# An opening stage that loads, makes the first modulation and norms together; norm's scale and shift carried into the first projection

### What is the reference?

```python
xs = x_sample + grid_pos_embed(rows, D_MODEL).astype(x_sample.dtype)
xp = x_prompt
...
def modulation(cvec, w, b):
    m = jax.nn.silu(cvec) @ w + b
    return [z[:, None, :] for z in jnp.split(m, N_MOD, axis=-1)]
...
def block(x, mods, nw, fw_in, fw_out, mixer, params, init_state):
    sh1, sc1, g1, sh2, sc2, g2 = mods
    h = rms_norm(x, nw[0]) * (1 + sc1) + sh1
    out, state = mixer(h, init_state, *params)   # begins with h @ w_in
```

### What was edited?

The three opening stages become one, `stage_begin`. The residual, c and c_ctx, and all sixteen pieces of `mod_w` (as eight transfers into space of their own) are issued at the start; the constants come in three parts. x is transposed by chunks of tokens; squares are summed by a reduction. The stage ends with `xr`, which is x over its root mean square without scale and shift, and with the factor `amp`. The projection's split of h multiplies by `amp` as it goes, and the shift is split as two more columns beside the 640 (`more=2` gives the second half's products 322 columns). What the two columns yield is copied out of PSUM and added as a bias when a unit is taken out. Semaphores are shared with later stages, which count from an offset, and the arena's base moves by 16 columns. The diff, cut to its core (the bodies of the old stages stand above):

```diff
+    re_sems = [sem(f"mod_w_in{n}_then_re_{k}") for n, k in enumerate((
...
+    def stage_begin(xr):
         rows = take(NVT, P)
         xin = take(NCH, DM)
+        crow = take(P)
+        sq = take(2, DM)
+        modrow = take(2, 2, P)
         d_all = take(2 * KC)
...
+        mw = take(2 * KD, DM)
...
+        x_in, c_in, pos_in = sem("x_in"), sem("c_in"), sem("pos_in")
+        mw_in, (cleared, ct_s, cs_s, xt_s, xv_s, vt_s) = re_sems, ri_sems
+        mk_s = sem("begin_mod_products")
+        sq_s, rd_s, ss_s, m_s, rt_s, h_s, dg_s, sp_s = norm_sems
+        norm_tiles[0] += NCH
+        norm_turns[0] += 1
+        sums, root, spread = bank[:, 5, 0:NCH], small[:, 11:16], pair[0][:, 0:T]
+        acc, turned = [bank[:, 6 + v, 0:256] for v in range(2)], [bank[:, 2 + v, 0:256] for v in range(2)]
+        mod_made[0] += 2
+
+        def fetches(sp):
+            sp.dma_start(xin[:, 0:4, :], a["x_sample"].rearrange("b (c p) f -> p (b c) f", p=P)).then_inc(x_in, 16)
+            sp.dma_start(xin[:, 4, :], a["x_prompt"].rearrange("b p f -> p (b f)")).then_inc(x_in, 16)
+            for u in range(KD):
+                v, k = u // 4, 2 * (u % 4)
+                sp.dma_start(mw[:, 2 * u:2 * u + 2, :],
+                             a["mod_w"][0, k * P:(k + 2) * P, v * DM:(v + 1) * DM].rearrange("(k p) n -> p k n", p=P)
+                             ).then_inc(mw_in[u], 16)
...
+            act.dma_start(const[:, C_ID:C_ID + P], a["consts"][:, C_ID:C_ID + P]).then_inc(c_in, 16)
+            act.dma_start(crow[0:8, :], a["c_ctx"].rearrange("(r c) -> r c", c=P)).then_inc(c_in, 16)
+            act.dma_start(crow[8:16, :], a["c"].rearrange("b (r c) -> (b r) c", c=P)).then_inc(c_in, 16)
+            act.dma_start(const[:, C_POSR:NCONST], a["consts"][:, C_POSR:NCONST]).then_inc(pos_in, 16)
+            act.wait_ge(cleared, 2)
...
             put(V_MODB, a["mod_b"].rearrange("l (r c) -> (l r) c", c=P), 96)
             put(V_NORM, a["norm_w"].rearrange("l j (r c) -> (l j r) c", c=P), 32)
+            act.wait_ge(ct_s, 1)
+            for s in range(2):
+                A.activation(cs_T[:, :, s], bank[:, 5, 8 * s:8 * s + 8], ACT.Silu).then_inc(cs_s, 1)
+            load(const[:, C_ONE:C_POSR], a["consts"][:, C_ONE:C_POSR])
             put(V_CW, a["ev_a_conv_w"].rearrange("e w (r c) -> (e w r) c", c=P), 24)
...
             put(V_ONW, a["od_norm_w"].rearrange("e (r c) -> (e r) c", c=P), 16)
-            put(V_C, a["c_ctx"].rearrange("(r c) -> r c", c=P), 8)
-            put(V_C + 8, a["c"].rearrange("b (r c) -> (b r) c", c=P), 8)
             put(V_N, a["state_mlstm_n"].rearrange("b e d h k -> (b e d h) k"), 8)
-            load(xin[:, 0:4, :], a["x_sample"].rearrange("b (c p) f -> p (b c) f", p=P))
-            load(xin[:, 4, :], a["x_prompt"].rearrange("b p f -> p (b f)"))
+
+            def squares(c):
+                act.wait_ge(xv_s, c + 1)
+                if c >= 2:
+                    act.wait_ge(rd_s, c - 1)
+                A.activation(sq[:, c % 2, :].rearrange("p (f t) -> p f t", f=KD), x[:, :, chunk(c)],
+                             ACT.Square).then_inc(sq_s, 1)
+
+            for c in range(NCH):
+                squares(c)
             load(small[0:16, 0:1], a["ev_a_gate_b"].rearrange("e t d h -> (e t d h)").rearrange("(r c) -> r c", c=1))
             load(small[0:64, 1:2], a["od_dt_bias"].rearrange("e d h -> (e d h)").rearrange("(r c) -> r c", c=1))
             load(small[0:64, 2:3], a["od_a_log"].rearrange("e d h -> (e d h)").rearrange("(r c) -> r c", c=1))
             load(small[:, 3:11], a["state_mlstm_m"].rearrange("b e d h -> (b e d h)").partition_broadcast(P))
             load(d_all, a["od_d"][0].partition_broadcast(P))
+            act.wait_ge(m_s, 1)
+            A.activation(root, root, ACT.Sqrt).then_inc(rt_s, 1)
+            for v in range(2):
+                act.wait_ge(mk_s, v + 1)
+                A.activation(modrow[:, v], pieces(acc[v]), ACT.Copy).then_inc(mod_row, 1)
             act.wait_ge(loaded, 16 * nloads[0])
-
...
+            def make(units):
+                for u in units:
+                    v, k = u // KD, u % KD
+                    pe.wait_ge(mw_in[u // 2], 16)
+                    for j in range(4):
+                        mm = E.matmul(acc[v][32 * j:32 * j + 32], cs_T[:, k, :], mw[:, u, 256 * j:256 * j + 256],
+                                      start=(k == 0), stop=(k == KD - 1))
+                    if k == KD - 1:
+                        mm.then_inc(mk_s, 1)
+
+            def turn(v):
+                pe.wait_ge(mod_row, v + 1)
+                for b in range(2):
+                    mm = E.transpose(turned[v][:, b * P:(b + 1) * P], modrow[:, v, b, :], ident)
+                mm.then_inc(mod_turned, 1)
+
+            pe.wait_ge(c_in, 48)
+            E.transpose(bank[:, 5, 0:16], crow[0:16, :], ident[0:16, 0:16]).then_inc(ct_s, 1)
+            pe.wait_ge(x_in, 32)
+            for c in range(NCH):
+                if c >= 2:
+                    pe.wait_ge(xv_s, c - 1)
+                for f in range(KD):
+                    mm = E.transpose(bank[:, 2 * (c % 2) + f // 4, (f % 4) * P:(f % 4 + 1) * P],
+                                     xin[:, c, f * P:(f + 1) * P], ident)
+                mm.then_inc(xt_s, 1)
+            pe.wait_ge(cs_s, 2)
+            make(range(0, 4))
+            pe.wait_ge(rd_s, CT)
+            pe.wait_ge(h_s, NCH)
             pe.wait_ge(loaded, 16 * nloads[0])
             for t in range(NVT):
                 mm = E.transpose(bank[:, 4, t * P:(t + 1) * P], rows[:, t, :], ident)
             mm.then_inc(vt_s, 1)
...
+            for c in range(NCH):
+                mm = E.matmul(sums[:, c:c + 1], rstd[:, chunk(c)], ones[:, 0:1], start=True, stop=True)
+            mm.then_inc(ss_s, 1)
+            make(range(4, 7))
+            for c in range(NCH):
+                pe.wait_ge(dg_s, c + 1)
+                mm = E.matmul(spread[:, chunk(c)], ones, rstd[:, chunk(c)], start=True, stop=True)
+            mm.then_inc(sp_s, 1)
+            make(range(7, 11))
+            turn(0)
+            make(range(11, 16))
+            turn(1)
 
...
+            V.memset(rows[:, :, :], 0.0).then_inc(cleared, 1)
+            V.memset(cs_T[:, :, :], 0.0).then_inc(cleared, 1)
+
+            def taken(c):
+                dve.wait_ge(xt_s, c + 1)
+                for half in range(2):
+                    xt, pt = x[:, 4 * half:4 * half + 4, chunk(c)], bank[:, 2 * (c % 2) + half, :]
+                    if c == CT:
+                        ins = V.tensor_copy(xt, pt.rearrange("p (f t) -> p f t", f=4))
+                        continue
+                    pos = posc.unsqueeze(2).to_broadcast([P, 4, 2, 64]) if half else \
+                        posr[:, :, 2 * c:2 * c + 2].unsqueeze(3).to_broadcast([P, 4, 2, 64])
+                    ins = V.tensor_tensor(xt.rearrange("p f (r c) -> p f r c", r=2),
+                                          pt.rearrange("p (f r c) -> p f r c", f=4, r=2), pos, ALU.add)
+                ins.then_inc(xv_s, 1)
+
+            def added(c):
+                dve.wait_ge(sq_s, c + 1)
+                ins = V.tensor_reduce(rstd[:, chunk(c)], sq[:, c % 2, :].rearrange("p (f t) -> p t f", f=KD), AX_X, ALU.add)
+                ins.then_inc(rd_s, 1) if c < CT else ins.then_inc(h_s, NCH)
+
+            dve.wait_ge(pos_in, 16)
+            for c in range(NCH):
+                taken(c)
+                if c:
+                    added(c - 1)
+            added(CT)
+            dve.wait_ge(vt_s, 1)
+            lv.done(V.tensor_copy(vec[:, :], bank[:, 4, :]))
+            dve.wait_ge(ss_s, 1)
+            V.tensor_scalar(root, sums, 1.0 / DM, EPS, ALU.mult, ALU.add).then_inc(m_s, 1)
+            dve.wait_ge(rt_s, 1)
+            lv.done(V.reciprocal(root, root))
+            for c in range(NCH):
+                V.tensor_scalar(rstd[:, chunk(c)], ident, root[:, c:c + 1], None, ALU.mult).then_inc(dg_s, 1)
+            dve.wait_ge(sp_s, 1)
+            for k in range(KD):
+                V.tensor_tensor(xr[:, k, :], x[:, k, :], spread, ALU.mult)
+            for v in range(2):
+                dve.wait_ge(mod_turned, v + 1)
+                t0 = KD * v
+                jbs = lambda w: w.rearrange("p (j b) -> p j b", j=4)
+                V.tensor_tensor(mod[:, t0:t0 + 8, :].rearrange("p (j b) s -> p j b s", j=4),
+                                turned[v].rearrange("p (b j q) -> p j b q", b=2, j=4)[:, :, :, 0:2],
+                                jbs(vec[:, V_MODB + t0:V_MODB + t0 + 8]).unsqueeze(3).to_broadcast([P, 4, 2, 2]),
+                                ALU.add).then_inc(mod_added, 1)
+            dve.wait_ge(mod_added, 2)
+            lv.done(V.scalar_tensor_tensor(amp[:, :, :], mod[:, KD:2 * KD, :], 1.0,
+                                           vec[:, V_NORM:V_NORM + KD].unsqueeze(2).to_broadcast([P, KD, 2]),
+                                           ALU.add, ALU.mult))
 
         return pe, act, dve, fetches
 
...
```

(173 more changed lines are left out.)

43 lines of the change are left out of this document (20 added, 23 removed).

### Where does the old version spend its time?

One profiled execution on the slowest core, in us unless ns is written; L12 is line 12 of the kernel. 1 busy time (PEld: TensorE's weight loads), 2 busy tenths in 40 slices (PEclk: granted clock), 3 DMA queues, 4 the chain that ended last, 5 costly groups with the idle time before them and its releaser, 6 DMA issues.

```text
span 2647.9 us, 51570 instructions
## 1 busy us (share of the span) xinstructions
PE 2386.4 (90%) x21477; PEld 2221.2 (84%) x21477; DVE 1324.0 (50%) x2484; ACT 889.9 (34%) x1805; POOL 0.2 (0%) x4
## 2 busy tenths in 40 slices
PE   3899898788997899999995899999986989999998
PEld 1899876378886899999993888888875989999997
DVE  2544235456656443334225477788886353333422
ACT  1432312333333322223113465655664132222312
POOL 0000000000000000000000000000000000000000
PEclk7899868699999999999997999999998999999999
DMA  6122224400000222222224433333354222222222
GB/s 223 48 72 79 88 82 160 135 3 7 3 3 14 64 72 72 79 73 61 74 58 174 113 99 95 102 98 97 97 163 132 72 64 73 79 74 72 66 72 78
DMA packets 319610, 217.82 MB, mean 82 GB/s; under 512 B 11656, under 2 KB 304918, under 8 KB 318998
## 3 DMA queue, kind: packets, MB, share of 16 engines
q1 hardware_dynamic: 261088, 180.18, 22.6%
q10 hardware_dynamic: 58294, 34.41, 4.4%
HBM read 206.27 MB, written 8.29 MB: 81 GB/s over the span
## 4 chain that ended last, share of the span: by engine, by line
PE 79%; DVE 13%; ACT 3%; DMA 2%; issue 2%; ACTq 1%; DVEq 0%; SPq 0%
PE bank L280 49%; PE bank L2336 11%; PE bank L1304 2%; PE bank L424 1%; DMA ring<-in_mod_w_dram 1%; PE bank L2371 1%; DVE arena L1544 1%; PE bank L1403 1%; PE bank L2375 1%; DVE ring_low L2429 1%; PE bank L1421 1%; DVE arena L1546 1%; PE bank L827 1%; PE bank L826 1%; PE bank L846 1%
## 5 line engine op out<-in xcount | busy, mean ns | idle before, releaser
L289 DVE TENSOR_TENSOR w_split<-ring,w_split 128x1024 fp32r<-128x1024 f32 (+1 forms) x192 | 230.7, 1203 | 655.4 <-ACT w_split L286 655.2
L280 PE MATMUL bank<-shifted_high,w_split 128*128 128x320 f32 (+1 forms) x2816 | 538.3, 313 | 10.5 <-DVE shifted_low L1957 10.5
L280 PEld LDWEIGHTS bank<-shifted_high,w_split 128*128 128x128 f32 x2816 | 448.3, 190 | 11.0 <-issue 11.0
L286 ACT ACTIVATE w_split<-ring 128x1024 fp32r<-128x1024 f32 (+1 forms) x192 | 199.6, 1041 | 697.7 <-PE bank L280 342.9
L280 PE MATMUL bank<-wide_high,w_split 128*128 128x320 f32 x1920 | 370.3, 313 | 29.5 <-DVE wide_low L1803 13.2
L280 PEld LDWEIGHTS bank<-wide_high,w_split 128*128 128x128 f32 x1920 | 306.8, 191 | 34.1 <-issue 23.5
L280 PE MATMUL bank<-shifted_low,w_split 128*128 128x320 f32 (+1 forms) x1408 | 323.2, 311 | 0.0
L280 PE MATMUL bank<-narrow_high,w_split 128*128 128x320 f32 x1280 | 243.4, 312 | 19.3 <-DVE narrow_low L301 16.9
L280 PEld LDWEIGHTS bank<-shifted_low,w_split 128*128 128x128 f32 x1408 | 241.0, 191 | 0.0
L280 PE MATMUL bank<-wide_low,w_split 128*128 128x320 f32 x960 | 221.3, 312 | 0.0
L280 PEld LDWEIGHTS bank<-narrow_high,w_split 128*128 128x128 f32 x1280 | 203.6, 190 | 20.0 <-issue 17.4
(11 more groups left out here) (415 smaller groups left out, 3172.1 us busy)
## 6 DMA issues: line engine op xcount, KB each, us to landing
ring<-in_mod_w_dram SPq DMA_DIRECT2D x96, 512.0 KB, 5.0
ring<-in_ffn_w_in_dram SPq DMA_DIRECT2D x88, 512.0 KB, 3.7
ring<-in_od_w_in_dram SPq DMA_DIRECT2D x48, 512.0 KB, 4.1
arena<-cumulative_decays ACTq DMA_DIRECT2D x80, 256.0 KB, 3.6
ring<-in_ev_w_in_dram SPq DMA_DIRECT2D x32, 512.0 KB, 3.8
ring<-in_ffn_w_out_dram SPq DMA_DIRECT2D x32, 512.0 KB, 3.8
ring<-in_od_w_out_dram SPq DMA_DIRECT2D x16, 512.0 KB, 4.0
ring<-in_ffn_w_out_dram SPq DMA_DIRECT2D x16, 384.0 KB, 3.3
```

Source lines behind the costliest of these rows:

```text
L280: mm = E.matmul(bank[:, 2 * pr + b, 0:HT + more * b], w_split[:, ws, w, k, :], r(k)[:, b * HT:(b + 1) * HT + more * b], start=st and n == ...
L286: return A.activation(w_split[:, ws, 0, 0:kt], ring[:, s, 0:kt], ACT.Copy)
L289: return V.tensor_tensor(w_split[:, ws, 1, 0:kt], ring[:, s, 0:kt], w_split[:, ws, 0, 0:kt].bitcast(F32), ALU.subtract)
```

### How fast was the old version?

| | us |
|---|---|
| median of 3 executions | 2649.16 |
| their range | 2648.62 to 2654.87 |
| span of the profiled execution | 2647.9 |
| TensorE busy in it | 2386.4 (90%) |
| VectorE busy | 1324.0 (50%) |
| ScalarE busy | 889.9 (34%) |
| DMA, mean over the span | 82 GB/s |

### What happened to the run time?

New time over old: 0.9931, so faster.

The changed kernel took 2632.32 us (median of 4, 2626.51 to 2634.83) beside 2648.89 us for the kernel before (4, 2646.94 to 2654.87): a ratio of 0.9931, with a 95% interval of 0.9913 to 0.9949. It is faster by 16.6 us, clear of noise, but 11 us less than the 28 forecast. Timed again, six executions had a median of 2627.07 us beside 2650.74 us (17 executions), 23.7 us less, ratio 0.9912 (0.989 to 0.9934). The forecast range ended at 2631 us: the first median lies 1.3 us above it, the second inside.

A forecast was written before the change was run, and what follows sets the result against it. The prediction took TensorE, unbroken from the first product, as the bound: that product comes 30.5 us earlier, about 1.6 and 0.6 us are given back, net 28 us. It predicted 2621 us, range 2612 to 2631.

The forecast's parts named there:

- the 28 forecast: Whole kernel: net saving of 28 us, from a first product 30.5 us earlier less what is given back.
- the overlap in the opening: Opening: weights stream from the start beside the loads; first product near 51 us instead of 81.5, 30.5 us earlier.
- the sixteen pieces of weights: Opening: 12.6 MB of weights and loads at 306 GB/s last 41 us, or 37; weights land at 37 to 41.
- the last small load: Opening: squares and sums done at 27 us, the last small load landed at 30 us.
- the work: Opening after the last small load: transposes, sums, spread and products reach 39 us, eight multiplications of about 0.83 reach 45.5.
- the opening closed: End of the merged opening stage: it should close near 46 to 47 us.
- the first splits: Projection's start: splitting the first weights and first piece of h adds 4.5 us before the first product.
- What was given back: Projection: two scaled instructions per piece of h cost about 1.6 us, two more columns in 768 products 0.6 us.
- The strongest way to a slower time: Projection: added copy and waits delay the next weights' split, 1 us in each of 32 units, 2653 us; slower 0.02.
- the forecast's first: Whole kernel: TensorE runs unbroken from the first product at 81.5 us, so what the opening saves before it, the kernel saves.

### Why was the prediction right in its mechanism and too large in its sum?

**What made the kernel faster is the overlap in the opening.** Load, modulation and norm took 78.0 us one after the other and 49.15 us as one stage; the first product of the projection went from 81.52 to 52.87 us. The prediction had 81.5 to 51, from the weights' transfers running beside the loads. With the merged stage alone (scale and shift still applied in it) the opening took 57.58 us and the kernel was 13.2 us faster, its state-space scan, of which more below, long too (556.0 us); with scale and shift moved into the projection alone it was not faster at all (ratio 1.000, 0.9989 to 1.0011). The second part pays only on top of the first: when the modulation is the last thing to be ready, it takes eight scaled multiplications and eight shifts off the path behind it, 8.4 us of opening (57.58 to 49.15).

**The opening's terms.** The forecast let the sixteen pieces of weights land at 37 to 41 us, from the 306 GB/s of the old stage. The transfers ran at 400 GB/s, and no product waited for them. Against that the last small load landed at 34.5 us, not 30: ScalarE issues it only after its squares, at 27.4 us, and it then needed 7.08 us. Behind it the work was shorter than priced (18.4 us to the first product instead of 21). Together that leaves 28.65 us instead of 30.5. Of the work behind the load, the opening closed at 49.15 us, not 46 to 47, and the first splits took 3.7 us, not 4.5.

**What was given back.** Two instructions per piece of h and two columns more per second product were priced at 2.2 us; from the first product to its end the projection went from 228.8 to 231.1 us, 2.3 us. The strongest way to a slower time, that the added copy out of PSUM would hold up every unit by 1 us, did not come: TensorE is busy 229.7 of the 231.1 us.

**The step that failed** is the forecast's first: that what the opening saves before the first product, the kernel saves. It holds for about 1430 us; there the changed kernel was 26.8 us ahead, near the 28 forecast. Then the state-space scan, with unchanged instructions, took 557.64 us instead of 546.50 in the profiles, at a mean granted clock of 0.96 instead of 0.98. In six groups of that loop TensorE waits 2.0 us for VectorE, in both kernels alike. After these waits the clock fell to 1.2 GHz all six times in both profiles of the changed kernel, but only the first two times in both profiles of the kernel before; by the end of this part of the loop the four falls more had cost some 8 us. With twelve useless products put into that wait the changed kernel's scan took 544.8 us, and the kernel 2616.2 us instead of 2627.1 (six executions) or 2632.3 (the first four), each in a separate timing in which the kernel before took 2649 to 2651; the kernel before, filled in the same way, took 2646.1 instead of 2649.6. Between the filled kernels lie 29.9 us at the median and 25.0 us in the two profiles, around the forecast 28.

So the change made what was forecast, and the changed kernel's scan lost 9 to 11 us of it again (555.3 and 557.6 us in its two profiles against 546.5), about 8 of them behind waits after which TensorE's clock fell, more than a thousand microseconds later. How much of that the medians show varies: the shortfall was 11 us in the first timing and 4 in the second (23.7 us faster), whose profile also has a linear attention 5.7 us shorter than in the kernel before (145.4 against 151.1).

The Trainium skill ("TensorE: Matmul & The Clock Gate", section "HAM oscillation — how this bites in real kernels") describes such a loop, in which TensorE waits in every turn and pays for the clock's return each time: "The HAM transition cost (Part 1) is paid 32 times instead of once." (HAM is the page's name for what sets the clock.) The traces agree in part: the scan took 553.8 to 557.6 us where the clock fell after all six waits and 543.5 to 544.8 where the waits are filled, but in the kernel before four of the six, equally long, were followed by no fall (545.9 and 546.5 us).

**What stays open** is why the kernel before kept its clock after four of the six waits in both of its profiles (546.5 and 545.9 us) and four profiles of kernels that differ from it did not, one of them with the old opening (553.8). The loop's instructions and the length of the waits are the same. What the traces show to differ is small: the third of the waits, where they part, ends 215.9 and 216.1 us after the stage's start in the two profiles of the kernel before, and 216.4 to 216.8 in the other four. No run shows that this decides it. Single executions of the changed kernel go down to 2618.2 us at a mean clock of 0.949, the clock of the filled kernel, so the scan is perhaps not long every time; no profile of such an execution was taken.

### What carries over to other kernels?

Loads, a first small matrix product and a norm that don't need one another belong in one stage, with all transfers issued at the start; then look at which load is issued last: here it held TensorE for 11.0 us. A scale and shift moved into the consumer paid here only where it took the last thing that becomes ready off the path. Microseconds saved early are not safe in a kernel whose later loops leave TensorE waiting a little in every turn: read stage lengths and granted clock of both kernels, and give that wait something to do before judging a change of one per cent.

### What did the runs show of the hardware that was not expected?

After the same wait of 2.0 us, among the same instructions, TensorE's clock fell to 1.2 GHz or stayed at 2.4; in the scan four falls more make some 8 us. The linear attention's stage varies too, and in both kernels: 151.1, 147.3 and 145.6 us in three profiles of the kernel before (the third with the scan's wait filled), 148.3, 145.4 and 146.0 in three of the changed kernel (the third likewise). Executions of one kernel spread over 14 to 18 us here (2642.95 to 2656.90 in 17 of the kernel before, 2618.24 to 2636.13 in 6 of the changed one), more than the 10.4 us between the merged stage alone (2637.51 us) and the whole change (2627.07).

With many transfers under way at once the DMA moved 400 GB/s, where the stage before, four pieces at a time, had 306. The Trainium skill ("HBM Reference", section "Specifications (TRN2)") says that a core streaming alone measures about 425 GB/s, well above its share when both cores of a pair stream; the 400 GB/s of this trace come near it, above the 306 of the old stage, and by that figure the 12.6 MB would be an estimated 30 us.
